# Gate logits of a sparse-attention layer: weight halves side by side in one stationary operand, 16 products in place of 48

## The chip, the cores and the metric

The kernel runs on one core of a Trainium2 chip. Its time is the device time of one execution in microseconds (us), the median over several. Engines are named as the profile names them: PE is TensorE's matmul, PEld its weight load, DVE is VectorE, ACT is ScalarE, POOL is GpSimd, and SP is SyncE, which issues most of the transfers.

## The reference

A trunk of two decoder layers over 256 tokens of width 2048: first a retention layer, then a layer of sparse attention with three branches (compressed keys, selected blocks, sliding window). Each branch of each of the 16 heads has a gate, the sigmoid of one column of the layer's input projection. These 16 x 3 = 48 gate logits per token are what the change is about:

```python
proj = h @ w_in
q, kc_raw, vc_raw, ks, vs, kw, vw, g, z = jnp.split(proj, offs, axis=-1)
gates = jax.nn.sigmoid(g.astype(jnp.float32)).reshape(B, S, G, R, NSA_BRANCHES)
...
return gb[..., 0:1] * o_cmp + gb[..., 1:2] * o_slc + gb[..., 2:3] * o_win
```

`h` is the normalised residual, `w_in` has 2048 rows, and the gate columns are 48 of its 7216 columns.

## The kernel before

**Split precision.** Every large product is computed from two float32r halves of each operand: `hi` is the operand rounded to float32r, `lo` is what the rounding left. A product is hi x hi + hi x lo + lo x hi, three TensorE products. The activations are kept transposed in `hT` as 16 blocks of 128 rows (k), each with its high half (256 tokens) and its low half (256 tokens) side by side: `hT[:, k, :, :]` is 128 x 512. `hT_hi` and `hT_lo` are views of the halves.

**Chunks.** The projections read their weights through a ring of four slots of 512 KB each (`w_raw`). For each chunk ScalarE casts the high half (`w_hi`, L472), VectorE subtracts to get the low half (`w_lo`, L711), and TensorE multiplies. ScalarE and VectorE work three chunks ahead (`ahead`). The transfer into a slot is released by the VectorE instruction that last read it. Where the output is wanted transposed (`chunk_T`, L1070 and L1071), the weights are stationary: one product moves the 512 columns of both activation halves, and one moves the 256 high columns past the low weights. The two halves of the 512-column output are added on the way out of PSUM, by a ScalarE copy of the second half to `low_part` (L528) and a VectorE addition (L761). Elsewhere (`chunk`, L1045 to L1047) the activations are stationary and 512 weight columns move, in three products.

**Around the gates.** The sparse layer's first part runs 28 chunks, c = 0 to 27, of seven projections. Each engine's program walks through the same c, with extra work written in by hand at certain c; engines meet by semaphores alone. The gates' path is:

- c = 16, ScalarE (L634): cast the 128 x 768 gate weights (16 blocks of 48 columns) into `yT_hi`, which is idle there.
- c = 17, VectorE (L934): the low half into `yT_lo`, then signal `gw_done`.
- c = 24, TensorE (L1264 to L1266): for each of 16 k, three products of 256 moving columns into `acc[0][0]`. The stationary slice is 128 columns wide, of which the first 48 are the wanted ones; the rows that the others give are not read.
- c = 25, VectorE (L938): copy 48 x 256 from PSUM to `gatesT` in `arena`. TensorE computes chunk 25, the scores of the first head (`head_scores`, L1211), waits for `gatesT_ready`, and transposes the two 48 x 128 tiles (L1272) into `acc[0][1]`.
- c = 26, ScalarE (L638): sigmoid with the token's norm factor as its scale, into `gates`, which VectorE needs at c = 27.

`both` is a 128 x 60 constant, the sum of the identity's columns 0 to 59 and 64 to 123, so row p has a one in column p and row p + 64 has a one in column p as well. Before, it only adds up two halves in the compression MLP (L1242, a float32 product). `ident` is the 128 x 128 identity. Other lines that are named below: L1228 is a float32 product of two token tiles that spreads the norm factors over the partitions, L1236 are float32 products with 60 stationary columns, and L1286 are transposes of a 47-column tile.

Of the kernel before, what the change touches and what calls it, by code (L numbers as in the profile page):

```python
# [31 lines left out]
P = 128  # L32
# [15 lines left out]
def trunk(nc, x, x_cols, columns, ret_w_in, ret_w_out, nsa_w_in, cmp_w1_k, cmp_w2_k,  # L48
# [30 lines left out]
    with ExitStack() as ctx:  # L79
# [3 lines left out]
        def sem(name):  # L83
            return ctx.enter_context(nc.semaphore(name))
# [88 lines left out]
        qhT = piece(5120, R, S)  # L173
        prob = piece(6144, 2, SCORES)
        v_now = piece(6144 + 2 * SCORES, 4, P)
        gatesT = arena[0:NG, 0:S]
        cmp_prob = piece(4096 - 64, 32 + NC)

        final_gain = piece(0, D)
# [38 lines left out]
        pad_made = sem("pad_made")  # L218
        window_ready, hid_psum, hid_ready, cmp_psum, cmp_ready = sem("window_ready"), sem("hid_psum"), sem("hid_ready"), sem("cmp_psum"), sem("cmp_ready")
        gw_hi, gw_done, gates_psum, gates_ready = sem("gw_hi"), sem("gw_done"), sem("gates_psum"), sem("gates_ready")  # L220
        gatesT_psum, gatesT_ready = sem("gatesT_psum"), sem("gatesT_ready")

        score_psum, score_read, negmax_ready, exp_done = sem("score_psum"), sem("score_read"), sem("negmax_ready"), sem("exp_done")
# [242 lines left out]
        def _(act):  # L466
# [141 lines left out]
            for c in range(4 * KV_GROUPS):  # L608
                ahead(KV_Q, c)
                if c == 0:  # L610
                    norm_high(3)
                if c == 3:
                    act.wait_ge(rstd_row_psum, 1)
                    act.wait_ge(squares_done, 2 * CG)
                    act.copy(rstd_row, side[0][:, 0:S]).then_inc(rstd_row_ready, 1)
                if c % 4 == 3 and c // 4 in KV_T:
                    i = KV_T[c // 4]
                    take_low(H + i, 4 * KV_Q + c + 1, KV_USES + i + 1)
                if c in (5, 9):
                    take_halves(0 if c == 5 else 1)  # L620
                if c in (6, 10):
                    compress(0 if c == 6 else 1)
                if c in (7, 11):
                    n = 0 if c == 7 else 1
                    act.wait_ge(cmp_psum, n + 1)
                    if n == 0:
                        act.copy(ksT[:, :, 0:NC], side[3][:, 0:G * NC].rearrange("p (g c) -> p g c", g=G)).then_inc(cmp_ready, 1)
                    else:
                        for i in range(2):
                            ins = act.copy(vcmp[32 * i:32 * i + NC, :], side[3][0:NC, :])  # L630
                        ins.then_inc(cmp_ready, 1)
                if c == 16:
                    act.wait_ge(w1_in, 32)
                    act.copy(yT_hi[:, 0:3, :].rearrange("p a b -> p (a b)"), gate_w.rearrange("p a b -> p (a b)")).then_inc(gw_hi, 1)  # L634
                if c == 26:
                    act.wait_ge(gates_psum, 1)
                    for t in range(TT):
                        act.activation(gates[:, t, :], acc[0][1][:, t * NG:(t + 1) * NG], ACT.Sigmoid, scale=rstd[:, 1, t:t + 1]).then_inc(acc_free[0], 1)  # L638
                if c == FIRST_SCORES + 1:
                    head_exps(0, 0)  # L640
# [66 lines left out]
        def _(dve):  # L707
# [196 lines left out]
            for c in range(4 * KV_GROUPS):  # L904
                n = 4 * KV_Q + c + 1
                if c == FIRST_SCORES + 1:
                    dve.wait_ge(alibi_in, 48)
                    head_scores(0, 0)
                ahead(KV_Q, c)
                if c == 0:  # L910
                    norm_low(3)
                if c == 1:
                    mean_square(1)
                if c in (3, 7, 11, 19, 23):
                    if c == 3:
                        dve.wait_ge(rstd_row_ready, 1)
                    if c == 7:
                        dve.wait_ge(window_ready, 1)
                    if c == 19:
                        dve.wait_ge(half_psum, 2)  # L920
                    i = KV_T[c // 4]
                    to = (rawT, rawT, ksT[:, :, NC:NC + S], qhT, kwT[:, :, :])[i]
                    take_T(H + i, *(to[:, m, :] for m in range(4)))
                    scale_T(to, (KV_USES + i + 1, KV_USES + i + 1), float(DH) ** -0.5 if c == 19 else 1.0)
                if c in (4, 8):
                    make_window(c // 4 - 1)
                if c == 12:
                    dve.wait_ge(half_psum, 2)
                    dve.memset(cmp_prob[:, NC:32], 0.0).then_inc(pad_made, 1)
                if c == 15:  # L930
                    take_v(n, vs)
                if c == 17:
                    dve.wait_ge(gw_hi, 1)
                    dve.tensor_tensor(yT_lo[:, 0:3, :].rearrange("p a b -> p (a b)"), gate_w.rearrange("p a b -> p (a b)"),  # L934
                                      yT_hi[:, 0:3, :].rearrange("p a b -> p (a b)").bitcast(F32), ALU.subtract).then_inc(gw_done, 1)
                if c == 25:
                    dve.wait_ge(gatesT_psum, 1)
                    dve.tensor_copy(gatesT, acc[0][0][0:NG, 0:S]).then_inc(gatesT_ready, 1)  # L938
                if c == 27:

                    dve.wait_ge(*bank_free(0, 1, NSA_USES[0]))
                    cmp_gates = gates[:, 0, 0:NG:BRANCHES]
                    dve.tensor_scalar(cmp_gates, cmp_gates, seen[:, 0:1], None, ALU.mult).then_inc(gates_ready, 1)
                    dve.wait_ge(gates_ready, 1)
                    head_probs(0, 0)
                    take_v(n, vw)
# [80 lines left out]
        def _(pe):  # L1027
# [186 lines left out]
            for c in range(4 * KV_GROUPS):  # L1214
# [39 lines left out]
                if c == 24:  # L1254


                    pe.wait_ge(gw_done, 1)
                    pe.wait_ge(*bank_free(0, 1, NSA_USES[0] - 1))
                    ghi = yT_hi[:, :, :].rearrange("p a b -> p (a b)")
                    glo = yT_lo[:, :, :].rearrange("p a b -> p (a b)")  # L1260
                    for k in range(KT):
                        w = slice(k * NG, k * NG + P)
                        o = acc[0][0][:, 0:S]
                        pe.matmul(o, ghi[:, w], hT_hi[:, k, :], start=(k == 0), stop=False)  # L1264
                        pe.matmul(o, ghi[:, w], hT_lo[:, k, :], start=False, stop=False)
                        ins = pe.matmul(o, glo[:, w], hT_hi[:, k, :], start=False, stop=(k == KT - 1))  # L1266
                    ins.then_inc(gatesT_psum, 1)
                if c == FIRST_SCORES:
                    head_scores(0, 0)
                    pe.wait_ge(gatesT_ready, 1)  # L1270
                    for t in range(TT):
                        ins = pe.transpose(acc[0][1][:, t * NG:(t + 1) * NG], gatesT[:, t * P:(t + 1) * P], ident[0:NG, 0:NG])  # L1272
                    ins.then_inc(gates_psum, 1)

            def transpose_probs(g, r):
# [128 lines left out]
```

## Time and profile before

| | |
|---|---|
| time, median of 3 runs | 1235.55 us (1235.28 to 1236.17) |
| the profiled execution | 1235.51 us |
| its span, first to last instruction | 1233.5 us |
| PE busy | 1220.9 us (99%) |
| PEld busy | 1026.2 us (83%) |
| DVE busy | 721.4 us (58%) |
| ACT busy | 557.2 us (45%) |
| DMA | 223.81 MB, 181 GB/s on average |

Busy times count a record from its start to its modelled end. Records of matmuls that follow each other overlap, so the distance from start to start is the pace, and the record's own length is not.

### The profile page before, as it was taken

How to read it: one execution, taken by the hardware profiler on the slowest of the kernel's cores; microseconds unless marked ns; L12 is line 12 of the kernel's file. 1: busy time of each engine (PE TensorE's matmuls, PEld its weight loads, DVE VectorE, ACT ScalarE, POOL GpSimd, SP SyncE). 2: the span in 40 equal slices, each digit the busy share in tenths (PEclk: the TensorE clock that was granted, in tenths of full speed). 3: DMA queues.
4: the chain of work that ended last, by engine and by line, in shares of the span. 5: the costliest groups of instructions: out<-in, count | busy, mean ns of one | idle time of the engine just before them, and what ended most of it. 6: DMA issues, size and time to landing. Idle time of an engine off the chain costs nothing.

```text
span 1233.5 us, 16028 instructions
## 1 busy us (share of the span) xinstructions
PE 1220.9 (99%) x6204; PEld 1026.2 (83%) x6204; DVE 721.4 (58%) x835; ACT 557.2 (45%) x719; POOL 40.6 (3%) x47
## 2 busy tenths in 40 slices
PE   8999999999999999999999999999999999999997
PEld 7788888888888888888888888888888787887876
DVE  6554465465465464564564567555556577676776
ACT  6644343343343343343344355333445566463463
POOL 0000000000000000000000010000000000000000
PEclk9999999999999999999999999999999999999999
DMA  9955555555555555555555575646543355544422
GB/s 323 365 175 197 179 173 200 171 175 199 170 186 188 170 195 179 172 201 175 174 197 180 176 272 173 241 137 205 178 154 113 137 164 171 174 140 150 158 69 102
DMA packets 130141, 223.81 MB, mean 181 GB/s; under 512 B 7232, under 2 KB 40528, under 8 KB 129712
## 3 DMA queue, kind: packets, MB, share of 16 engines
q1 hardware_dynamic: 127936, 215.77, 51.8%
q0 software_dynamic: 1728, 7.10, 1.6%
q8 instruction: 31, 0.51, 0.2%
q10 hardware_dynamic: 432, 0.31, 0.1%
q14 instruction: 14, 0.11, 0.0%
HBM read 221.06 MB, written 2.10 MB: 181 GB/s over the span
## 4 chain that ended last, share of the span: by engine, by line
PE 94%; DMA 3%; issue 1%; ACT 1%; SPq 1%; DVE 1%; POOLq 0%; POOL 0%; DVEq 0%; ACTq 0%
PE acc L1070 23%; PE acc L1045 15%; PE acc L1047 15%; PE acc L1046 15%; PE acc L1071 12%; DMA w_raw<-in_ret_w_in 3%; PE side L1211 2%; PE side L1297 2%; PE side L1045 1%; PE side L1046 1%; PE side L1047 1%; PE side L1285 1%; PE side L1236 1%; PE side L1127 1%; PE side L1156 0%
## 5 line engine op out<-in xcount | busy, mean ns | idle before, releaser
L711 DVE TENSOR_TENSOR w_lo<-w_raw,w_hi 128x2048 fp32r<-128x2048 f32 x196 | 448.3, 2289 | 336.9 <-ACT w_hi L472 335.5
L472 ACT CAST w_hi<-w_raw 128x2048 fp32r<-128x2048 f32 x196 | 372.8, 1909 | 359.3 <-PE acc L1047 239.7
L1070 PE MATMUL acc<-hT,w_hi 128*128 128x512 f32 x1216 | 431.7, 399 | 0.0
L1071 PE MATMUL acc<-hT,w_lo 128*128 128x256 f32 x1216 | 340.1, 280 | 0.0
L1070 PEld LDWEIGHTS acc<-hT,w_hi 128*128 128x128 f32 x1216 | 228.2, 188 | 54.5 <-issue 1.1
L1071 PEld LDWEIGHTS acc<-hT,w_lo 128*128 128x128 f32 x1216 | 229.4, 189 | 0.7
L1045 PE MATMUL acc<-w_hi,hT 128*128 128x512 f32 x544 | 212.7, 391 | 0.6 <-DVE qT L761 0.6
L1047 PE MATMUL acc<-w_hi,hT 128*128 128x512 f32 x544 | 211.9, 389 | 0.0
L1046 PE MATMUL acc<-w_lo,hT 128*128 128x512 f32 x544 | 211.7, 389 | 0.0
L1045 PE MATMUL acc<-w_hi,yT_hi 128*128 128x512 f32 x320 | 125.6, 393 | 0.0
L1047 PE MATMUL acc<-w_hi,yT_lo 128*128 128x512 f32 x320 | 124.6, 389 | 0.0
L1046 PE MATMUL acc<-w_lo,yT_hi 128*128 128x512 f32 x320 | 124.5, 389 | 0.0
L1045 PEld LDWEIGHTS acc<-w_hi,hT 128*128 128x128 f32 x544 | 102.2, 188 | 21.8 <-DVE w_lo L711 0.9
L1047 PEld LDWEIGHTS acc<-w_hi,hT 128*128 128x128 f32 x544 | 102.1, 188 | 21.4
L1046 PEld LDWEIGHTS acc<-w_lo,hT 128*128 128x128 f32 x544 | 102.2, 188 | 20.6
L1045 PEld LDWEIGHTS acc<-w_hi,yT_hi 128*128 128x128 f32 x320 | 60.1, 188 | 14.6 <-issue 2.3
L1047 PEld LDWEIGHTS acc<-w_hi,yT_lo 128*128 128x128 f32 x320 | 60.1, 188 | 12.6
L1046 PEld LDWEIGHTS acc<-w_lo,yT_hi 128*128 128x128 f32 x320 | 60.1, 188 | 12.1
L748 DVE TENSOR_TENSOR res<-acc,res 128x512 f32<-128x512 f32 x88 | 56.5, 683 | 17.7 <-PE acc L1047 17.3
L528 ACT COPY stage<-acc 128x256 f32<-128x256 f32 x80 | 29.6, 370 | 69.3 <-PE acc L1071 67.6
L761 DVE TENSOR_TENSOR arena<-acc,stage 128x256 f32<-128x256 f32 x40 | 16.4, 421 | 38.2 <-ACT stage L528 38.0
L602 ACT ACTIVATE arena<-arena,negmax 128x128 f32<-128x128 f32 x64 | 28.4, 446 | 20.4 <-DVE negmax L883 20.4
(181 smaller groups left out, 891.2 us busy)
## 6 DMA issues: line engine op xcount, KB each, us to landing
w_raw<-in_ret_w_in SPq DMA_DIRECT2D x184, 512.0 KB, 4.3
w_raw<-in_nsa_w_in SPq DMA_DIRECT2D x112, 512.0 KB, 4.2
w_raw<-in_ret_w_out SPq DMA_DIRECT2D x64, 512.0 KB, 4.5
w_raw<-in_nsa_w_out SPq DMA_DIRECT2D x32, 512.0 KB, 4.7
w_raw<-in_ret_w_in SPq DMA_DIRECT2D x12, 256.0 KB, 5.6
res<-in_x SPq DMA_DIRECT2D x2, 1024.0 KB, 11.2
arena<-in_nsa_cmp_w_k POOLq DMA_DIRECT2D x1, 2048.0 KB, 11.1
arena<-in_nsa_cmp_w_v POOLq DMA_DIRECT2D x1, 2048.0 KB, 10.5
```

The lines of the kernel that those rows point to most:

```text
L472: act.copy(w_hi[:, s, :, :], w_raw[:, s, :, :]).then_inc(hi_done, 1)
L528: act.copy(low_part[m % 3], parts[m][:, S:2 * S]).then_inc(low_copied, 1)
L602: act.activation(prob[:, b, a:z], prob[:, b, a:z], ACT.Exp, bias=negmax[:, t, b + 1:b + 2], accum_out=sums[:, t, b + 1:b + 2])
L711: dve.tensor_tensor(w_lo[:, s, :, :], w_raw[:, s, :, :], w_hi[:, s, :, :].bitcast(F32), ALU.subtract).then_inc(lo_done, 1)
L748: dve.tensor_tensor(at, acc[pair][t][:, :], at, ALU.add).then_inc(acc_free[pair], 1)
L1045: pe.matmul(o, xT_hi[:, k0 + i, tok], w_hi[:, s, i, :], start=a, stop=False)
L1046: pe.matmul(o, xT_hi[:, k0 + i, tok], w_lo[:, s, i, :], start=False, stop=False)
L1047: ins = pe.matmul(o, xT_lo[:, k0 + i, tok], w_hi[:, s, i, :], start=False, stop=z)
L1070: pe.matmul(parts[m][:, :], w_hi[:, s, i, w], hT[:, k, :, :], start=(k == 0), stop=False)
L1071: ins = pe.matmul(parts[m][:, 0:S], w_lo[:, s, i, w], hT[:, k, 0, :], start=False, stop=(k == KT - 1))
L1211: ins = pe.matmul(side[2 + b][:, a - extra:z], qhT[:, r, t * P:(t + 1) * P], keys[:, 0:z - a + extra], start=True, stop=True)
L1297: pe.matmul(side[2 + t][:, :], v_now[:, 2 * b + keys, :], pT[:, b, tile, :], start=first, stop=False)
```

## The change

High and low gate weights are laid out in one stationary operand of 112 columns: 48 of the high half, 16 zeros, 48 of the low half, one such block of 128 columns per k; `yT_hi` holds the blocks k = 0 to 7 and `yT_lo` those of k = 8 to 15. One product per k moves all 512 columns of `hT[:, k, :, :]`. The output is 112 x 512: rows 0 to 47 are high weights, rows 64 to 111 low weights; columns 0 to 255 are high activations, the rest low activations. ScalarE copies the columns 256 to 511 to `low_part[1]`, VectorE adds them to the columns 0 to 255, and `gatesT` is 112 x 256. The two row groups are added in the step that turns the tile: in place of a transpose with the identity stands a float32 product with `both[0:112, 0:48]`. The product low x low, which was left out before, is now part of the sum.

```diff
-        gatesT = arena[0:NG, 0:S]
+        gatesT = arena[0:64 + NG, 0:S]
+        gw_halves = [y[:, :, :].rearrange("p a b -> p (a b)").rearrange("p (k n) -> p k n", n=P) for y in (yT_hi, yT_lo)]
...
                 if c == 16:
                     act.wait_ge(w1_in, 32)
-                    act.copy(yT_hi[:, 0:3, :].rearrange("p a b -> p (a b)"), gate_w.rearrange("p a b -> p (a b)")).then_inc(gw_hi, 1)
+                    for i in range(2):
+                        ins = act.copy(gw_halves[i][:, :, 0:NG], gate_w[:, 8 * i:8 * i + 8, :])
+                    ins.then_inc(gw_hi, 1)
+                if c == 25:
+                    act.wait_ge(gatesT_psum, 1)
+                    act.copy(low_part[1][0:64 + NG, :], acc[0][0][0:64 + NG, S:2 * S]).then_inc(gates_low, 1)
...
                 if c == 17:
                     dve.wait_ge(gw_hi, 1)
-                    dve.tensor_tensor(yT_lo[:, 0:3, :].rearrange("p a b -> p (a b)"), gate_w.rearrange("p a b -> p (a b)"),
-                                      yT_hi[:, 0:3, :].rearrange("p a b -> p (a b)").bitcast(F32), ALU.subtract).then_inc(gw_done, 1)
+                    for i in range(2):
+                        dve.memset(gw_halves[i][:, :, NG:64].bitcast(F32), 0.0)
+                        ins = dve.tensor_tensor(gw_halves[i][:, :, 64:64 + NG], gate_w[:, 8 * i:8 * i + 8, :], gw_halves[i][:, :, 0:NG].bitcast(F32), ALU.subtract)
+                    ins.then_inc(gw_done, 1)
                 if c == 25:
-                    dve.wait_ge(gatesT_psum, 1)
-                    dve.tensor_copy(gatesT, acc[0][0][0:NG, 0:S]).then_inc(gatesT_ready, 1)
+                    dve.wait_ge(gates_low, 1)
+                    dve.tensor_tensor(gatesT, acc[0][0][0:64 + NG, 0:S], low_part[1][0:64 + NG, :], ALU.add).then_inc(gatesT_ready, 1)
...
                     pe.wait_ge(gw_done, 1)
                     pe.wait_ge(*bank_free(0, 1, NSA_USES[0] - 1))
-                    ghi = yT_hi[:, :, :].rearrange("p a b -> p (a b)")
-                    glo = yT_lo[:, :, :].rearrange("p a b -> p (a b)")
                     for k in range(KT):
-                        w = slice(k * NG, k * NG + P)
-                        o = acc[0][0][:, 0:S]
-                        pe.matmul(o, ghi[:, w], hT_hi[:, k, :], start=(k == 0), stop=False)
-                        pe.matmul(o, ghi[:, w], hT_lo[:, k, :], start=False, stop=False)
-                        ins = pe.matmul(o, glo[:, w], hT_hi[:, k, :], start=False, stop=(k == KT - 1))
+                        ins = pe.matmul(acc[0][0][0:64 + NG, :], gw_halves[k // 8][:, k % 8, 0:64 + NG], hT[:, k, :, :], start=(k == 0), stop=(k == KT - 1))
                     ins.then_inc(gatesT_psum, 1)
                 if c == FIRST_SCORES:
                     head_scores(0, 0)
                     pe.wait_ge(gatesT_ready, 1)
                     for t in range(TT):
-                        ins = pe.transpose(acc[0][1][:, t * NG:(t + 1) * NG], gatesT[:, t * P:(t + 1) * P], ident[0:NG, 0:NG])
+                        ins = pe.matmul(acc[0][1][:, t * NG:(t + 1) * NG], gatesT[:, t * P:(t + 1) * P], both[0:64 + NG, 0:NG], start=True, stop=True)
                     ins.then_inc(gates_psum, 1)
```

## Rows read from the trace of the kernel before

**Rows 1.** The page: busy share of PE, granted clock in 40 slices.

```profile
PE 1220.9 (99%) x6204; PEld 1026.2 (83%) x6204; DVE 721.4 (58%) x835; ACT 557.2 (45%) x719; POOL 40.6 (3%) x47
...
PEclk9999999999999999999999999999999999999999
```

**Rows 2.** The page: chain that ended last, by engine.

```profile
PE 94%; DMA 3%; issue 1%; ACT 1%; SPq 1%; DVE 1%; POOLq 0%; POOL 0%; DVEq 0%; ACTq 0%
```

**Rows 3.** Waits of PE, whole run, first and last of five: us, times, longest.

```profile
PE acc L1100 <- ACT w_hi L494: 2.1, 1, 2.1
...
PE acc L1100 <- DVE hT L730: 0.2, 1, 0.2
```

**Rows 4.** Windows: length; busy us (x) of PE, PEld, DVE, ACT, POOL; clock, DMA.

```profile
893.24:898.74 5.50, 5.50 (x26) 4.50 (x25) 3.94 (x3) 2.19 (x2) 0.00 (x0) 1.00 0.56 188
898.74:904.36 5.62, 5.62 (x49) 5.62 (x48) 2.29 (x1) 1.91 (x1) 0.00 (x0) 1.00 0.56 189
904.36:909.84 5.48, 5.48 (x27) 4.52 (x26) 0.42 (x1) 0.00 (x0) 0.00 (x0) 1.00 0.57 192
```

**Rows 5.** Tile yT_hi at the gates: ns min/median/max, first and last start.

```profile
L1264 PE MATMUL acc<-hT,yT_hi x16: 276/276/283, 898.7 to 904.0; 128*128 128x256 f32 x16
...
L934 DVE TENSOR_TENSOR yT_lo<-vw,yT_hi x1: 951/951/951, 858.1 to 858.1; 128x768 fp32r<-128x768 f32 x1
```

**Rows 6.** Groups by line and form, whole run: busy us, mean ns.

```profile
L1045 PE MATMUL side<-w_hi,hT 128*128 128x512 f32 x64 | 25.2, 394 | 0.0
...
L1045 PEld LDWEIGHTS side<-w_hi,hT 128*128 128x128 f32 x64 | 12.0, 188 | 2.7 <-issue 0.2
...
L1236 PEld LDWEIGHTS side<-arena 128*60 128x60 f32 x128 | 6.9, 133 | 0.5 <-issue 0.5
...
L1286 PEld LDWEIGHTS side<-ident,arena 128*47 128x47 f32 x16 | 2.0, 123 | 0.0
```

**Rows 7.** The chain in a transposed chunk: start us, us, what.

```profile
879.62 0.24 PE acc L1070
```

**Rows 8.** The chain at the gate transposes and the product behind.

```profile
911.36 0.25 PE acc L1272 x2
911.61 0.46 PE side L1045
```

**Rows 9.** The chain at a float32 pair of 128 columns.

```profile
765.57 0.44 PE side L1228 x4
766.02 0.24 PE acc L1070
```

**Rows 10.** The chain at one float32 product of 60 columns.

```profile
792.47 0.16 PE side L1242 x2
792.63 0.29 PE acc L1070
```

**Rows 11.** Timeline of DVE: start us, us, instruction, idle before it.

```profile
861.51 2.29 DVE L711 TENSOR_TENSOR w_lo<-w_raw,w_hi 128x2048 fp32r<-128x2048 f32 x1 [2.48 <-ACT w_hi L472]
...
893.84 0.42 DVE L761 TENSOR_TENSOR kwT<-acc,stage 128x256 f32<-128x256 f32 x1 [0.77 <-ACT stage L528]
...
900.94 2.29 DVE L711 TENSOR_TENSOR w_lo<-w_raw,w_hi 128x2048 fp32r<-128x2048 f32 x1 [2.99 <-ACT w_hi L472]
904.56 0.42 DVE L938 COPY arena<-acc 48x256 f32<-48x256 f32 x1 [1.33 <-PE acc L1266]
911.47 0.65 DVE L875 SCALAR_TENSOR_TENSOR arena<-dist,slopes,side 128x414 f32<-128x414 f32 x1 [6.49 <-PE side L1211]
```

**Rows 12.** Timeline of ACT, the same columns.

```profile
853.92 1.91 ACT L472 CAST w_hi<-w_raw 128x2048 fp32r<-128x2048 f32 x1 [3.00 <-PE acc L1071]
...
893.44 0.37 ACT L528 COPY stage<-acc 128x256 f32<-128x256 f32 x1 [1.04 <-PE acc L1071]
...
899.00 1.91 ACT L472 CAST w_hi<-w_raw 128x2048 fp32r<-128x2048 f32 x1 [3.37 <-PE side L1047]
910.09 1.90 ACT L472 CAST w_hi<-w_raw 128x2048 fp32r<-128x2048 f32 x1 [9.18 <-PE side L1047]
```

More of the change, by code:

```diff
@@ L220, in trunk @@
         gw_hi, gw_done, gates_psum, gates_ready = sem("gw_hi"), sem("gw_done"), sem("gates_psum"), sem("gates_ready")
+        gates_low = sem("gates_low")
         gatesT_psum, gatesT_ready = sem("gatesT_psum"), sem("gatesT_ready")
```

## The prediction, made before the changed kernel ran

> **What bounds the kernel now.** I began with the page's busy shares and the granted clock: TensorE's matmuls are busy in 99% of the span, and the clock is at its upper level, 2.4 GHz, in all forty slices [rows 1]. A share of 99% alone doesn't prove a bound, since the records overlap. So I read the chain that ended last next: 94% of it is TensorE's own work [rows 2]. Then the table of who waited for whom, for TensorE: five waits in the whole run, the longest of 2.1 us, all of them in the first layer, and none in or behind the stretch that the diff touches [rows 3]. From that stretch to the end, TensorE is never released by a transfer or another engine. What shortens its instruction stream there should reach the end one for one, unless it makes a new wait.
>
> The last view is the table of windows around the gate products [rows 4]. The 48 products run from 898.74 to 904.36 us: 5.62 us, or 117 ns each, with no gap at either end. The windows ahead of and behind them hold 24 products of 512 moving columns each, in 5.50 and 5.48 us, so 229 and 228 ns for a product. The stretch is 0.46% of the span. That caps what any rewriting of it can bring at about 5.6 us, before it pays for anything put in its place.
>
> **The change, part by part.**
>
> *Products.* Removed are 48 products of 256 columns, 5.62 us on the path [rows 4]. Added are 16 of 512 columns. The amount of moving data falls from 48 x 256 = 12,288 columns to 16 x 512 = 8,192, since the high activations no longer stream by twice per k. (Low weight times low activation is now formed as well: it costs nothing in columns.) The record of one product is no guide to the price: 276 ns for 256 columns and 394 ns for 512 [rows 5, 6] are latencies of instructions that overlap. The pace is what counts. The neighbours give 228 to 229 ns [rows 4]. A product of 512 columns that moves the very tile that the new ones move, hT with both halves, stands in the chain at 0.24 us [rows 7]. I take 232 ns, between the neighbours' 228 and the chain's 0.24: 16 x 0.232 = 3.71 us. Bounds: 16 x 0.228 = 3.65 and 16 x 0.24 = 3.84. Saved: 5.62 - 3.71 = 1.91 us (1.78 to 1.97).
>
> Here a rule stands beside the row. The Trainium skill, "TensorE: Matmul & The Clock Gate", section "Back-to-back issue gap", has N/2.4 + 2.5 ns for products in a stream, 216 ns at 512 columns and 109 at 256. This trace has 228 and 117, 6 to 7% more for both. By the rule the new stretch would be 3.45 us, some 0.3 us under mine.
>
> *The stationary operand.* It is now 112 columns wide, not 128. Weight loads have records of 188 ns at 128 columns, 133 at 60 and 123 at 47 [rows 6]: a line of 0.81 ns for a column, which gives about 175 ns at 112. Loads of 188 ns were already hidden under products paced at 117; with 228 there is more room. Cost 0.
>
> *Gate transposes.* Two transposes of a 48-row tile become two true float32 products with `both`, which add the two halves while they transpose. A float32 product is two records here. The old pair takes 0.25 us in the chain, and the first product behind it stands at 0.46 in place of about 0.23, so the pair costs 0.25 + 0.23 = 0.48 us [rows 8]. For the new pair there are two neighbours. Two float32 products of 128 columns took 0.44 us as four records, with the next product at its usual 0.24 [rows 9]. One float32 product of 60 columns took 0.16 us and stretched the next to 0.29: 0.16 + 0.05 = 0.21, twice that is 0.42 [rows 10]. So the new pair costs 0.42 to 0.44 if it leaves no gap behind, and up to 0.44 + 0.23 = 0.67 if the gap comes from the wait ahead of it and stays. Against 0.48 that is -0.06 to +0.19; I take the middle, +0.07 us.
>
> *ScalarE and VectorE between the products and the transposes.* The copy of 48x256 out of PSUM (0.42 us on VectorE [rows 11]) becomes a ScalarE copy of the low half, then a VectorE addition. The same forms stand in the trace: 0.37 us on ScalarE [rows 12], 0.42 on VectorE [rows 11]. What hides them is chunk 25 and the first scores on TensorE: products end at 904.36, transposes start at 911.36 [rows 4, 8], 7.0 us. In the new order the products start at 898.74 and end at about 902.45; with 0.2 us until the last has drained (VectorE's copy starts at 904.56, 0.2 us behind the next product's start), ScalarE copies to about 903.0. Its cast of this step, behind which the copy is queued, ended at 900.91, and its next cast waits for chunk 25 and starts only then, at 910.09 [rows 12], so nothing useful is held up behind the new wait. VectorE has its w_lo until 903.23 and adds to about 903.7; its next work waits for the scores [rows 11]. TensorE asks for the sum at 911.36 - 1.91 = 909.4. Left over: 5.7 us. Without this cover the handover would cost about 1.0 us (0.2 of drain, 0.37 + 0.42, and the hops between).
>
> *Preparing the weights, 38 us earlier.* ScalarE's cast becomes two of half the size; VectorE's subtraction of 0.95 us becomes two of half the size and two small memsets [rows 5]. By the rate of the old subtraction the 2 x 128 memset columns add at most 0.32 us, and the split about 0.1 on each engine. Behind them ScalarE idles 3.00 us [rows 12] and VectorE 2.48 [rows 11]. Cost 0; uncovered it would be about 0.5 us. No DMA is added or moved, and nothing changes on SP's or POOL's queue.
>
> *The sum.* 1.91 - 0.07 = 1.84 us saved. The profiled execution took 1235.51 us with a span of 1233.5, and stands at the median of the runs, 1235.55. Forecast: 1235.5 - 1.8 = **1233.7 us**. The terms' own bounds give savings of 1.78 - 0.19 = 1.59 to 1.97 + 0.06 = 2.03, so 1233.5 to 1233.9; the three runs shown differ by 0.9 us, which is the larger uncertainty.
>
> **The rivals.** A change of 0.2%, 2.47 us, is about what a measurement of this kernel can tell from none.
>
> *A. The new products run faster than any neighbour.* If the 6 to 7% by which this trace is slow came with the weight loads, narrower loads under longer products might lose it. For: the 48 products have loads busy throughout, 5.62 of 5.62 us [rows 4], so the 117 ns may be the loads' pace. Against: the 512-column neighbours, whose loads do have gaps (4.5 of 5.5 us), are still at 228. A further 12 ns on each product is 16 x 0.012 = 0.2 us; with the cheap end of the transposes the saving is 2.2 us: 1233.3 us, still inside 0.2%, which one run-to-run step could carry over. Chance 8%.
>
> *B. The saving is swallowed later.* A stage behind would have to be held by something that doesn't move with TensorE. For: the attention stages behind hand work among ScalarE, VectorE and TensorE. Against: TensorE has no wait behind 900 us [rows 3], and what VectorE and ScalarE wait for there is TensorE itself [rows 11, 12]. Time: 1235.5. Chance 7%.
>
> *C. Slower: the narrower load is not pulled ahead of the running product.* Then each product would pay its record of 394 ns [rows 6] and its load of 175 in turn: 16 x 0.569 = 9.1 us, 3.5 more than now, and with +0.07 this gives 1239.1 us, +0.29%. The mechanism ends slower from 5.62/16 = 351 ns for a product, and slower by 0.2% from (5.62 + 2.47 - 0.07)/16 = 501 ns. Against: loads of 60 and 47 columns lie on the same line as those of 128, and no group of loads shows a step [rows 6]. The rule that speaks for it is the Trainium skill's, "TensorE: Matmul & The Clock Gate", section "Weight-path perf modes": the fast weight load is on only when the number of weights is 128, and not for FP32. The line through the loads shows no such fast mode at 128 for this type, so there is none to lose. Chance 2%.
>
> *D. The handover is late* and TensorE waits for `gatesT_ready`. It needs the chain to be 5.7 us longer than worked out; a full w_lo and a full cast that fell between would be 4.2 us, still not enough. 1%, about 1235.
>
> **How the numbers follow.** My forecast has 82%, A 8%, B 7%, C 2%, D 1%. The range takes in A below and B above with half the spread of the runs: 1232.9 to 1235.4. Chances: faster by over 0.2% (under 1233.1 us) 0.09, from half of A and the lower edge of the forecast's spread; slower by over 0.2% 0.03, from C and what I have not seen; within 0.2% 0.88.
>
> **What the profile of the changed kernel would show.** The products as 16 records of 128x512 with a pace near 232 ns, from their first start to the next chunk's first start 3.65 to 3.84 us; 112-column loads of about 175 ns; the copy on ScalarE and the addition on VectorE done over 5 us ahead of the float32 pair; four records in that pair, 0.42 to 0.67 us with the stretch behind; no new row in TensorE's waits; and a span of about 1231.7. I am wrong if the products pace over 300 ns, if a wait of TensorE appears behind 900 us, or if the span moves by more than the gate stretch does.

## The result

The changed kernel takes **1232.70 us** (median of 14 runs, 1231.48 to 1234.82) against 1235.41 us for the kernel before (14 runs, 1234.66 to 1236.58). The ratio is 0.9978, with a 95% interval of 0.9971 to 0.9984, so it is faster by 2.7 us or 0.22%. The forecast was 1233.7 us, 1.8 us less than before, in a range of 1232.9 to 1235.4: the right direction, but the gain is 0.9 us larger and the time lies 0.2 us below the range. The interval of the ratio puts the gain between 2.0 and 3.6 us, so the surplus itself is known to be somewhere from 0.2 to 1.8 us; and the kernel before stood at 1235.41 in this set, 0.14 us under the 1235.55 from which the forecast started.

**The gate stretch came out as worked out.** The chain of the changed kernel (start us, us, what); it answers to [rows 4, 8]:

```profile
898.68 0.23 PE side L1056
898.91 3.67 PE acc L1269 x16
902.58 0.23 PE side L1054
...
908.04 1.36 PE side L1220 x8
909.39 0.38 PE acc L1275 x4
909.77 0.30 PE side L1054
910.08 0.23 PE side L1055
```

The 16 products take 3.67 us, 229 ns each: exactly the pace of the 512-column neighbours. The table of windows says the same, start to start (length, busy us and records of PE, PEld, DVE, ACT, POOL, then clock and DMA). TensorE has no gap, and its loads are no longer busy throughout, 2.80 of 3.67 us:

```profile
893.24:898.74 5.50, 5.50 (x26) 4.50 (x25) 3.94 (x3) 2.19 (x2) 0.00 (x0) 1.00 0.56 187
898.74:902.41 3.67, 3.67 (x17) 2.80 (x16) 1.46 (x1) 1.91 (x1) 0.00 (x0) 1.00 0.86 285
902.41:907.87 5.46, 5.46 (x25) 4.51 (x24) 1.16 (x2) 0.38 (x1) 0.00 (x0) 1.00 0.56 192
```

The groups of the new products and of the new pair, and their loads (busy us, mean ns):

```profile
L1269 PE MATMUL acc<-hT,yT_hi 128*112 128x512 f32 x8 | 2.0, 392 | 0.0
...
L1275 PE MATMUL acc<-vw,arena 112*128 112x48 f32 x4 | 0.5, 258 | 0.0
...
L1269 PEld LDWEIGHTS acc<-hT,yT_hi 128*112 128x112 f32 x8 | 1.4, 174 | 0.4
```

The load of 112 columns is 174 ns, where the prediction's line gave 175 [rows 6]. The new pair with the product behind it stands at 0.38 + 0.30 = 0.68 us in the chain; the old one had 0.25 + 0.46 = 0.71 [rows 8].

**The handover is hidden.** ScalarE and VectorE between the products and the pair (start us, us, instruction, idle before it), which answer to [rows 11, 12]. ScalarE first:

```profile
902.62 0.38 ACT L641 COPY stage<-acc 112x256 f32<-112x256 f32 x1 [1.70 <-PE acc L1269]
908.13 1.90 ACT L474 CAST w_hi<-w_raw 128x2048 fp32r<-128x2048 f32 x1 [5.14 <-PE side L1056]
```

and VectorE, with its instruction behind the preparation of the weights:

```profile
861.52 2.29 DVE L718 TENSOR_TENSOR w_lo<-w_raw,w_hi 128x2048 fp32r<-128x2048 f32 x1 [2.25 <-ACT w_hi L474]
...
903.16 0.41 DVE L947 TENSOR_TENSOR arena<-acc,stage 112x256 f32<-112x256 f32 x1
909.51 0.65 DVE L882 SCALAR_TENSOR_TENSOR arena<-dist,slopes,side 128x414 f32<-128x414 f32 x1 [5.94 <-PE side L1220]
```

The sum is ready at 903.57 us and TensorE asks for it at 909.39: 5.8 us in hand, where 5.7 were forecast. The longer preparation costs VectorE 0.23 us of its idle time (2.48 to 2.25) and nobody waits for it.

**So where do the other 0.7 to 0.9 us come from?** The two profiled executions differ by 1235.51 - 1232.59 = 2.92 us. Their chains run side by side to 0.01 us up to the gates. Behind the turn the changed kernel is 2.03 us ahead (its first transposes of probabilities start at 926.38 us, before at 928.41), and stays so to 1075 us. Then one stretch is paced faster. Before:

```profile
1075.49 0.66 PE side L1285 x6
...
1088.90 0.66 PE side L1285 x6
```

Changed:

```profile
1073.47 0.66 PE side L1288 x6
...
1086.69 0.66 PE side L1288 x6
```

This takes 13.41 us in the one and 13.22 in the other, for the same instructions: 0.2 us. The last part is the end of the program. VectorE's last instruction is 2.23 us ahead, but the span ends 2.7 us earlier, because SyncE's queue (SPq) waits less for the last store to land (us in total, times, longest). Before:

```profile
SPq L79 <- DMA out<-w_raw: 2.8, 1, 2.8
```

Changed:

```profile
SPq L79 <- DMA out<-w_raw: 2.3, 1, 2.3
```

The same half microsecond of that store, 1.6 us behind the end of VectorE's last instruction (columns as above), before:

```profile
1230.87:1231.37 0.50, 0.00 (x0) 0.00 (x0) 0.00 (x0) 0.00 (x0) 0.00 (x0) 0.50 1.03 336
```

Changed:

```profile
1228.64:1229.14 0.50, 0.00 (x0) 0.00 (x0) 0.00 (x0) 0.00 (x0) 0.00 (x0) 0.50 1.04 397
```

The transfer engines are as busy, but move 336 GB/s in the one and 397 in the other. And the time of the execution outside its span (its device time less the span) is 2.01 us before and 1.79 after. In sum 2.03 + 0.2 + 0.47 + 0.22 = 2.92. Counted from VectorE's last instruction it is the same picture: the span ends 4.23 us behind its end before, and 3.75 in the changed kernel. The experiments ask which of these belong to the change and which are chance.

### The profile page after: what moved, and what is told of

Its sections match the earlier page's. It is cut to its first block, busy times and chain, and to the rows that moved or that the text cites. A ratio compares the mean times of both kernels' runs of the same rounds, so it can differ in the third digit from the quotient of the medians.

```text
span 1230.8 us, 15973 instructions
## 1 busy us (share of the span) xinstructions
PE 1218.6 (99%) x6174; PEld 1023.6 (83%) x6174; DVE 721.7 (59%) x838; ACT 558.1 (45%) x721; POOL 40.6 (3%) x47
## 4 chain that ended last, share of the span: by engine, by line
PE 94%; DMA 3%; issue 1%; ACT 1%; SPq 1%; DVE 1%; POOLq 0%; POOL 0%; DVEq 0%; ACTq 0%
PE acc L1079 23%; PE acc L1054 15%; PE acc L1056 15%; PE acc L1055 15%; PE acc L1080 12%; DMA w_raw<-in_ret_w_in 3%; PE side L1220 2%; PE side L1300 2%; PE side L1054 1%; PE side L1056 1%; PE side L1055 1%; PE side L1288 1%; PE side L1245 1%; PE side L1136 1%; PE side L1165 0%
```

## The experiments

Four theories of the surplus are compared. T1: chance of one profile. T2: any shift of the remaining program by 2 us brings more. T3: the new instructions speed up the rest by their form. T4: the end of the program is shorter in the changed kernel, for a reason to be found. All runs are timed against the kernel before on the same chip, with 10 or 11 executions of each against 21 to 33 of before, unless it says otherwise. Positions in the chain, the wait for the store and VectorE's end come from one profiled execution of each run.

**again.** The changed kernel, unedited.

> The changed kernel once more, as the standard for the other runs of this set. Theory T1 (the change is worth what its own stretch and the turn behind it save, 1.95 + 0.03 us; what the two first profiles show beyond that, 0.2 us of pace and 0.5 us of the last store, is chance): about 2.0 us under the kernel before. Theory T2 (a shift of the whole remaining program by some 2 us brings further savings, in TensorE's pace and in the last store, whatever causes the shift): about 2.7 us under. Theory T3 (the new instructions themselves leave the rest faster, by their form): about 2.7 us under as well.

Ratio 0.9979 (0.9970 to 0.9988), 1233.15 against 1235.95 us. Its chain is 2.05 us ahead behind the gates, counted from where it stands at 85 us, and keeps this to the end: the 0.2 us of pace are absent, so they do not come with the change. The last store is waited for for 2.3 us again, and the executions lie 1.80 us outside the span on average, those of before 2.10.

**drop16.** The kernel before without 16 of its 48 products.

```diff
                         pe.matmul(o, ghi[:, w], hT_hi[:, k, :], start=(k == 0), stop=False)
-                        pe.matmul(o, ghi[:, w], hT_lo[:, k, :], start=False, stop=False)
```

> The kernel before with the 16 products of high weights and low activations left out (so that part of the gate logits is missing from its output) and nothing else changed: 16 x 117 ns = 1.87 us less on TensorE, in the old form. T1 and T3: 1.9 us under the kernel before. T2: 2.6 us under, as the shift is almost the same.

Ratio 0.9981 (0.9972 to 0.9990). The chain is 1.87 us ahead, as forecast, and the store is at 2.3 us though the gates have the old form. That speaks against T3 as far as the store goes. The time itself, -2.26 ± 0.63 us, lies between the theories, and the time outside the span stays near that of before, 1.99 against 2.10.

**plus8.** The changed kernel with 8 of its products issued twice.

```diff
+                        if k % 2:
+                            pe.matmul(acc[0][0][0:64 + NG, :], gw_halves[k // 8][:, k % 8, 0:64 + NG], hT[:, k, :, :], start=False, stop=False)
```

> The changed kernel with every second of its 16 products issued twice (the gate logits are then not the reference's): 8 x 229 ns = 1.83 us more, so the remaining program stands almost where it stood before. T1: 0.15 us under the kernel before. T2: 0.1 to 0.2 us under. T3: 0.9 us under. Against the changed kernel: +1.8 by T1 and T3, +2.5 by T2.

Ratio 0.9991 (0.9982 to 1.0000). The chain is only 0.22 us ahead, but the store is at 2.3 us and the time outside the span at 1.80. The program stands almost where it stood before, and still ends faster, by about 1.25 us, where T1 and T2 expected at most 0.2 and T3 0.9: T2 falls, and T1 with it.

**old_turn.** The new products with the old transposes.

```diff
-                        ins = pe.matmul(acc[0][1][:, t * NG:(t + 1) * NG], gatesT[:, t * P:(t + 1) * P], both[0:64 + NG, 0:NG], start=True, stop=True)
+                        ins = pe.transpose(acc[0][1][:, t * NG:(t + 1) * NG], gatesT[:, t * P:(t + 1) * P], ident[0:NG, 0:NG])
```

> The changed kernel with the 16 new products, but only rows 0 to 47 of their output are taken and turned by the old two transposes (the low weights' part is left out of the output). It parts the products from the float32 pair. From the traces the new pair with the stretched product behind it took 0.68 us and the old 0.71, so all theories: within 0.1 us of the changed kernel, the gate products' stretch at 3.67 us. If the pair is where the unexplained 0.7 us comes from, this run is 0.7 us slower than the changed kernel.

Ratio 0.9982 (0.9973 to 0.9992). The chain is 1.95 us ahead in place of 2.03 to 2.05, so the float32 pair saves 0.08 to 0.10 us against the transposes. It isn't where the surplus comes from.

**before_again**, **sem_only** and **no_sem** ask whether the end depends on the added semaphore. The first is the kernel before, unedited; the second only allocates `gates_low`; the third is the changed kernel with `both_made` counted to 2 in its place.

> The kernel before, a second profile. In the first profile the last store landed 4.2 us after VectorE's last instruction, in the four kernels profiled since 3.8, and the executions of the kernel before lie 2.1 us outside the span, those of the new form 1.8. T1 (chance in the one profile): 3.8 us here. T4 (the end of the program is slower in the old form, about 0.3 us outside the span and up to 0.4 in the last store): 4.2 us here, and 2.1 outside. Time equal to the kernel before.

> The kernel before with the changed kernel's additional semaphore allocated and nothing else. T4a (what ends faster in the new form is due to the semaphore and the renumbering of those behind it): 1.8 us outside the span in place of 2.1, and 0.3 to 0.7 us faster than the kernel before, with no instruction changed. T4b (it hangs on the program's length or on the new instructions) and T1: no difference.

> The changed kernel without the additional semaphore: the handover from ScalarE to VectorE uses a second count of an existing one. T4a: 2.1 us outside the span again and 0.3 to 0.7 us slower than the changed kernel, so about 2.0 to 2.2 under the kernel before. T4b: 1.8 us outside and no slower than the changed kernel, 2.7 under the kernel before.

Ratios 1.0002 (0.9993 to 1.0011), 0.9998 (0.9989 to 1.0007), 0.9979 (0.9970 to 0.9988). The store is at 2.8, 2.8 and 2.3 us, the time outside the span at 2.07, 2.06 and 1.82. The end follows neither chance nor the semaphore. The difference of the mean times of sem_only, -0.38 ± 0.37 us with no instruction changed, shows that a few tenths of a microsecond can come from the sample alone.

**f32_turn.** The kernel before with only the pair exchanged.

```diff
-                        ins = pe.transpose(acc[0][1][:, t * NG:(t + 1) * NG], gatesT[:, t * P:(t + 1) * P], ident[0:NG, 0:NG])
+                        ins = pe.matmul(acc[0][1][:, t * NG:(t + 1) * NG], gatesT[:, t * P:(t + 1) * P], both[0:NG, 0:NG], start=True, stop=True)
```

> The kernel before with the two gate transposes replaced by two float32 products with both[0:48, 0:48], which is an identity, and nothing else. From the traces the old pair with the product behind it took 0.71 us in the chain, the new one 0.68: 0.0 us of difference in the chain up to the next chunk, or up to 0.19 slower by the upper bound of the prediction, and no measurable change of the time by T1. By T4b it may show the shorter end (1.8 us outside) as well.

Ratio 1.0001 (0.9992 to 1.0010), and the chain falls 0.33 us behind: more than the upper bound of 0.19. Its chain:

```profile
911.48 1.36 PE side L1211 x8
912.83 0.57 PE acc L1272 x4
913.40 0.46 PE side L1045
```

The pair and the product behind it take 0.57 + 0.46 = 1.03 us, where the changed kernel has 0.68 for the same two float32 products. The two pairs differ in the number of rows, 48 or 112, of the stationary and of the moving tile alike. The weight loads show why. In this run:

```profile
911.79 0.64 PEld L1211 LDWEIGHTS side<-kwT,arena 128*128 128x128 f32 x4
912.76 0.52 PEld L1272 LDWEIGHTS acc<-vw,arena 48*128 48x128 f32 x4 [0.33 <-issue]
```

In the changed kernel:

```profile
908.35 0.64 PEld L1220 LDWEIGHTS side<-kwT,arena 128*128 128x128 f32 x4
909.02 0.63 PEld L1275 LDWEIGHTS acc<-vw,arena 112*128 112x128 f32 x4
```

The loads of 48 rows wait 0.33 us and start when the last full-height product is nearly through; those of 112 rows follow the loads ahead of them at once. The old transposes have 48 rows too, and the same 0.33 us in front of their loads (before and old_turn). So the gain of 0.03 us in the chain is a float32 pair that costs more, and a gap around it that vanished with the taller tile. Whether the stationary or the moving tile's height matters isn't parted, as both change together.

**halves** and **narrow** (one execution) ask what sets the pace. Each of the 16 products is split into two of 256 columns, in narrow with 48 stationary columns. The edit of narrow; in halves w is 64 + NG throughout:

```diff
-                        ins = pe.matmul(acc[0][0][0:64 + NG, :], gw_halves[k // 8][:, k % 8, 0:64 + NG], hT[:, k, :, :], start=(k == 0), stop=(k == KT - 1))
+                        for i in range(2):
+                            w = 64 + NG if k in (0, KT - 1) else NG
+                            ins = pe.matmul(acc[0][0][0:w, i * S:(i + 1) * S], gw_halves[k // 8][:, k % 8, 0:w], hT[:, k, i, :], start=(k == 0 and i == 0), stop=(k == KT - 1 and i == 1))
```

> The changed kernel with each of the 16 products split into two of 256 moving columns, with the same 112 stationary columns: 32 products, the same data. It parts the two explanations of the pace of 117 ns for 256 columns. If the moving data and the hop between products set it, 32 x 117 = 3.74 us, and the time of the changed kernel. If the load of 128 stationary columns set it, the load of 112 columns is shorter by 0.81 x 16 = 13 ns and the pace falls to about 109 at the least: 3.5 us. If loads of 112 columns are not pulled ahead any better than at this spacing, over 120 ns each: over 3.84 us.

> The same with 48 stationary columns only (high weights; the low weights' part is left out of the output, save for the first and the last k), 32 products of 256 moving columns. Load records of about 123 ns in place of 175. If the load has any share in the pace of products with 256 columns, it is under 117 ns here, down to about 107 to 110. If not, 117 again: 3.74 us for the stretch.

Ratio of halves 0.9978 (0.9969 to 0.9987); narrow took 1232.95 us. The chain of halves:

```profile
899.01 3.77 PE acc L1270 x32
902.78 0.23 PE side L1054
```

and that of narrow:

```profile
899.32 3.75 PE acc L1271 x32
903.07 0.23 PE side L1054
```

That is 118 and 117 ns for a product of 256 columns, with loads of 174 and 121 ns:

```profile
L1271 PEld LDWEIGHTS acc<-hT,yT_lo 128*48 128x48 f32 x14 | 1.6, 121 | 0.0
```

With 128 columns and loads of 188 ns the pace was 117 as well [rows 4, 6]. Three lengths of the load leave the pace the same, so it follows the moving columns. Splitting costs 0.1 us in all, so the saving comes from fewer moving columns (8,192 in place of 12,288) and hardly from fewer instructions.

**after_long** and **before_short** change the length of TensorE's program in the warm-up.

```diff
+++ after_long
-            for i in range(10):
+            for i in range(5):
                 pe.matmul(side[3][:, 0:P], stage[:, 0, 0:P], stage[:, 0, 0:P], start=True, stop=True)
+            for i in range(20):
+                pe.matmul(side[3][0:32, 0:32], stage[:, 0, 0:32], stage[:, 0, 0:32], start=True, stop=True)
+++ before_short
-            for i in range(10):
-                pe.matmul(side[3][:, 0:P], stage[:, 0, 0:P], stage[:, 0, 0:P], start=True, stop=True)
+            for i in range(2):
+                pe.matmul(side[3][:, :], stage[:, 0, 0:P], stage[:, 0, 0:1].to_broadcast([P, COLS]), start=True, stop=True)
```

> The changed kernel with 60 more TensorE instructions in the warm-up ahead of the first products (5 of the 10 warm-up products are replaced by 20 with 32 columns; the output is untouched), so TensorE's program is longer than before's: 16,033 instructions in place of 15,973. T4c (the shorter end is due to the length of TensorE's program, which moves where the end of it or something behind it lies): the last store is waited for for 2.8 us again in place of 2.3, the executions lie 2.1 us outside the span in place of 1.8, and the time is 0.75 us above the changed kernel, 2.0 under the kernel before. T4d (it is due to the shorter or other code at the gates itself): 2.3, 1.8, and the time of the changed kernel, 2.7 under the kernel before.

> The kernel before with 32 TensorE instructions fewer in the warm-up (2 products of 512 columns in place of 10 of 128; the output is untouched): 15,996 instructions, as many as the run without the 16 products. T4c: the last store is waited for for 2.3 us, the time outside the span between 1.8 and 2.1, and the execution 0.5 to 0.75 us faster than the kernel before though nothing at the gates is changed. T4d: 2.8 and 2.1 us and the time of the kernel before.

Ratios 0.9983 (0.9974 to 0.9992) and 1.0003 (0.9994 to 1.0012). The wait for the last store moves as T4c says, in both directions. after_long:

```profile
SPq L79 <- DMA out<-w_raw: 2.7, 1, 2.7
```

before_short:

```profile
SPq L79 <- DMA out<-w_raw: 2.3, 1, 2.3
```

The time outside the span does not follow in after_long (1.84 us), and the time of before_short is that of the kernel before. Its expected gain of 0.5 us or more is missing. The warm-up that it changes shows no extra cost in the profile: at 85 us its chain is 0.78 us behind the first profile of the kernel before, and that of before_again is 0.72 behind without any edit. The interval of 0.9 parts in a thousand, 1.1 us, can't tell 0 from 0.5.

**prep_only** and **after_mid_long** leave the warm-up alone.

```diff
+++ prep_only, against the kernel before (VectorE likewise: two subtractions, two dead memsets)
-                    act.copy(yT_hi[:, 0:3, :].rearrange("p a b -> p (a b)"), gate_w.rearrange("p a b -> p (a b)")).then_inc(gw_hi, 1)
+                    for a in (0, 384):
+                        act.copy(hi_row[:, a:a + 384], gw_row[:, a:a + 384])
+                    act.copy(hi_row[:, 768:896], gw_row[:, 0:128]).then_inc(gw_hi, 1)
+++ after_mid_long, against the changed kernel
                     ins.then_inc(gatesT_psum, 1)
+                    for i in range(30):
+                        pe.matmul(side[2][0:32, 0:32], gw_halves[0][:, 0, 0:32], hT_hi[:, 0, 0:32], start=True, stop=True)
```

> The kernel before with only ScalarE's and VectorE's programs as long as in the changed kernel (the cast of the gate weights in two parts and one dead copy, their low half in two parts and two dead memsets, in slack), TensorE's program as before. T5 (the 0.3 us outside the span is due to the length of ScalarE's or VectorE's program, the 0.5 us of the last store to TensorE's): 1.8 us outside the span, the last store waited for for 2.8 us, and 0.3 us under the kernel before. T6 (both are due to TensorE's code at the gates or its length): 2.1 outside, 2.8, no difference in time.

> The changed kernel with 30 tiny dead products (32 columns) right behind the 16 gate products, so TensorE's program has 60 instructions more, 16,033 in all, and the warm-up is as it was. The 30 cost 1 to 3.3 us of their own on TensorE (35 to 110 ns each), to be read from the trace as the shift of the later stages. T4c, T5: the last store is waited for for 2.7 to 2.8 us again. T5: 1.8 us outside the span; T6: 2.1. If the store's 0.5 us is real in the time, the time less the shift read from the trace is 0.5 us over the changed kernel's.

prep_only: ratio 1.0000 (0.9991 to 1.0009), store at 2.8 us, 1.88 us outside the span against 1.96 for the kernel before on this chip. The 0.3 us that T5 expects is missing from the time, and of the time outside only 0.08 us: T5 isn't borne out. after_mid_long: ratio 0.9989 (0.9980 to 0.9998). Its chain behind the gates:

```profile
899.53 3.66 PE acc L1269 x16
903.20 0.94 PE side L1272 x30
904.13 0.32 PE side L1054
```

The 30 tiny products cost 0.94 us and 0.09 in the next one. The store is back at the long time:

```profile
SPq L79 <- DMA out<-w_raw: 2.8, 1, 2.8
```

**All runs in one table.** "Gates" is how far the chain has moved at the first probability transposes behind the gates, less what it had moved at 85 us; the sum adds to it -0.5 us where the store waits 2.3 (-0.1 where 2.7) and the difference in the time outside the span from that of before in the same set. "Measured" is the difference of the mean times with 1.96 standard errors.

| run | instructions | gates | store waits | outside, this / before | sum | measured |
|---|---|---|---|---|---|---|
| changed, first set | 15,973 | -2.03 | 2.3 | 1.81 / 2.1 | -2.8 | -2.76 ± 0.48 |
| again | 15,973 | -2.05 | 2.3 | 1.80 / 2.10 | -2.85 | -2.66 ± 0.52 |
| no_sem | 15,973 | -2.03 | 2.3 | 1.82 / 2.08 | -2.79 | -2.77 ± 0.75 |
| old_turn | 15,969 | -1.95 | 2.3 | 1.80 / 2.10 | -2.75 | -2.54 ± 0.66 |
| halves | 16,005 | -1.91 | 2.3 | 1.81 / 2.11 | -2.71 | -2.59 ± 0.40 |
| drop16 | 15,996 | -1.87 | 2.3 | 1.99 / 2.10 | -2.48 | -2.26 ± 0.63 |
| plus8 | 15,989 | -0.22 | 2.3 | 1.80 / 2.10 | -1.02 | -1.25 ± 0.44 |
| after_long | 16,033 | -2.01 | 2.7 | 1.84 / 2.11 | -2.38 | -2.24 ± 0.69 |
| after_mid_long | 16,033 | -1.01 | 2.8 | 1.82 / 1.96 | -1.15 | -1.20 ± 0.43 |
| f32_turn | 16,032 | +0.33 | 2.8 | 2.05 / 2.08 | +0.30 | +0.32 ± 0.48 |
| prep_only | 16,033 | 0.00 | 2.8 | 1.88 / 1.96 | -0.08 | +0.05 ± 0.29 |
| before_again | 16,028 | 0.00 | 2.8 | 2.07 / 2.08 | 0.0 | +0.15 ± 0.33 |
| sem_only | 16,028 | 0.00 | 2.8 | 2.06 / 2.08 | 0.0 | -0.38 ± 0.37 |
| before_short | 15,996 | +0.01 | 2.3 | 2.01 / 2.11 | -0.6 | +0.02 ± 0.74 |

For the first set the 2.1 outside is taken from the later sets. Two rows fit their sum poorly, sem_only and before_short; the others are within 0.25 us. Taking only the gates and the time outside away from the measured differences leaves -0.35 us on average in the eight rows where the store waits 2.3 us (with before_short, the only one above zero), and -0.01 in the six others. In all sixteen profiles (these, the kernel before with 2.8 us, and narrow with 16,005 instructions and 2.3 us) the store is long from 16,028 instructions up and short to 16,005, whatever was added or left out and on which side of the gates. VectorE's last instruction parts them the same way: the span ends 3.75 to 3.78 us behind its end in the nine short programs and 4.19 to 4.23 in the seven long ones.

The packets of the last store show where the half microsecond arises. In all seven long programs 31 to 37 of the some 350 packets that start 1.2 to 3.2 us behind VectorE's end take more than 0.12 us, up to 0.23; in all nine short ones none takes more than 0.11. And the time outside the span goes with one 8 KB transfer of the queue that the profile calls instruction. It starts 4.9 to 5.2 us behind VectorE's last instruction in the seven programs with 1.75 to 1.82 us outside, at 5.3 to 5.4 in the three with 1.82 to 1.88 (after_long, after_mid_long, prep_only), at 6.1 in the four with 2.05 to 2.1, and is missing in drop16 and before_short (1.99 and 2.01). This is one profile of each, and no run moves the transfer alone, so that it sets this time isn't shown.

## Why the prediction was wrong, step by step

*Products.* Measured 3.67 us, at 229 ns. The saving was 1.95 us for a forecast 1.91. The rule of the Trainium skill that was weighed ("TensorE: Matmul & The Clock Gate", section "Back-to-back issue gap", 216 ns) would have given 3.45 us; this trace again stands 6% above it, so the neighbours' row was the better source. The prediction cites that rule as one for products in a stream. The section itself calls it the gap of isolated products and has about 131 ns at 512 columns for a stream of loads and products in the Trainium skill's measurements, which this trace's 229 ns does not bear out either.

*The stationary operand.* Right: 174 ns and hidden. halves and narrow go further and show that the load had no share in the pace even at 117 ns, which also ends rival A. Rival C needed 351 ns for a product; none came near. Of rivals B and D nothing is seen: TensorE has no wait behind 900 us in the changed kernel.

*Gate transposes.* Forecast +0.07 us in a range of -0.06 to +0.19; measured -0.03 in the chain and -0.08 to -0.10 by old_turn. The upper bound allowed for the case that the gap at the old pair comes from the semaphore wait ahead of it and stays. f32_turn and the loads' rows show that the gap comes with the 48-row tiles: the same wait stands ahead of the 112-row pair, without a gap. The forecast took the middle between the two cases and so missed by 0.1 us or a little more.

*Handover and preparation.* Right, within 0.1 us (handover) and inside the slack (preparation).

*Gates in all.* 2.03 us for a forecast 1.84, whose own bounds reached 2.03. By this part alone the time would have been 1233.4 us, inside the range.

*The step that failed* is the one from the chain to the time: "What shortens its instruction stream there should reach the end one for one", and the sum made from it, which left everything behind TensorE's stream as it was. The mechanism up to VectorE's last instruction held, but for 0.2 us of pace in the one profile. What was not in the sum is the end of the program: 0.5 us less in the last store and, with the new gates, 0.15 to 0.3 us less outside the span. The prediction's own sign of being wrong, that the span moves by more than the gate stretch does, is what the profile shows: 2.7 us against 2.03, to 1230.8 where 1231.7 was forecast. The range reached down to rival A and half the spread of three runs, 1232.9, and had no term for the end; its upper end of 1235.4 also left out the 1235.5 that it names for rival B.

**How far it is settled.** That the last store lands 0.5 us earlier with the shorter program is shown by the profiles, in both directions and with the gates untouched. That it counts in the time is supported by the -0.35 us that remain on average in the eight rows above, against -0.01 in the others. after_mid_long goes the same way without settling it: the changed kernel's -2.66 to -2.77 us with 1.02 us for the tiny products would be about -1.7, and -1.20 ± 0.43 was measured, 0.5 less, of which some 0.15 is a smaller gap in the time outside the span on that chip; the intervals leave room for no effect at all. before_short doesn't confirm it. Why a program some 30 instructions longer slows a transfer at its end is open: the bytes are the same, and they move at 336 to 344 GB/s in place of 393 to 397 in one half microsecond of the store, the one in which packets begin to take up to 0.23 us. As nearly every change of length was made in TensorE's program, it isn't shown either whether the length of the others would do the same. What sets the time outside the span is open as well: every variant with the new gates has 1.80 to 1.84 us (narrow, one execution, 1.75), every one with the old gates 1.88 to 2.11, the added semaphore does not account for it, and the 8 KB instruction transfer goes with it without being shown as its cause.

## What to carry to other kernels

On an engine that bounds the kernel, count the moving columns, and price each product by the start-to-start pace of products with the same number of columns beside it, not by the length of its record: here that priced the new 3.67 us of work to 0.05 us. A stationary operand with free columns can take a second operand's share: here the second set of 48 columns cost nothing that the chain shows. When the forecast change is some 0.1% of the time, keep room for effects at the end of the program, which here came to 0.7 of the 2.9 us between the two profiles, and read the last store and the time outside the span in both profiles before the surplus is put down to the change's mechanism.

## What the runs showed of the hardware

- With the height of the tiles goes whether a load runs on at once: loads of 48 rows behind full-height ones began 0.33 us late (before, old_turn, f32_turn), and the product behind the pair stood at 0.46 us; with 112 rows there was no wait and 0.30 us.
- The pace of products with 256 moving columns is 117 to 118 ns with loads of 188, 174 and 121 ns alike, and 229 ns at 512 columns. Products with 32 moving columns stood at 0.94 / 30 = 31 ns (after_mid_long).
- Identical stretches of 13 us ran at two paces, 13.41 and 13.22 us, in different executions; it is worth 0.2 us here. again and no_sem, with the same products, do not show it.
- The wait for the last store (1 MB in four transfers of 256 KB) was 2.3 us in all nine profiles of programs of 16,005 instructions or fewer, the changed one among them, and 2.7 to 2.8 in all seven of 16,028 or more, where some of its packets took up to 0.23 us in place of at most 0.11.
